# A decoder layer stack: the scalings of the last norm but one between the last block's additions, the last store in quarters

## The edit

In the last block (and only there) the sum of squares, the root and the scalings of the block before are asked for behind the second unit, not the fourth. The eight scalings, which were issued together, become four pairs, behind the additions of units 3, 4, 5 and 7. The last block's result is stored in four quarters of two feature groups each, not in two halves; the other blocks keep their halves.

```diff
--- before.py
+++ after.py
@@ -65,7 +65,13 @@
     for i, s in enumerate(order):
         for o in range(8):
             yield (name, s, o)
-            if o == 3 and i:
+            if nxt == "fin" and i == len(order) - 1:
+
+                if o == 1:
+                    yield ("nrm", nxt, order[i - 1])
+                if o in (3, 4, 5, 7):
+                    yield ("scale", order[i - 1], (3, 4, 5, 7).index(o))
+            elif o == 3 and i:
                 yield ("nrm", nxt, order[i - 1])
         yield ("sq", nxt, s)
 
@@ -824,8 +830,12 @@
 
         def ffn(f):
             for step in ffn_steps(f):
+                if step == ("nrm", "fin", ORDER_B[-2]):
+                    continue
                 if step[0] == "nrm":
                     norm_apply(*step[1:])
+                elif step[0] == "scale":
+                    norm_apply("fin", step[1], (step[2],))
                 elif step[0] == "kvn":
                     memory_norm()
                 elif step[0] == "xk":
@@ -1109,11 +1119,13 @@
         sp.wait_ge(act_copy, ("us", 4, 3))
         s.dma_start(out=nc_p.rearrange("p (g r) -> p g r", g=4), in_=uhist).then_inc(*st_st.mark("last"))
         for i in ORDER_B:
-            for half in range(2):
-                o_, i_ = x_part(i, 4 * half, 4 * half + 4)
-                sp.wait_ge(h_made, ("fin", i, 2 * half + 1))
-                s.dma_start(out=y_d[:, 8 * C0[i] + 4 * half * NS[i]:8 * C0[i] + 4 * (half + 1) * NS[i]].rearrange("p (k t) -> p k t", k=4),
-                            in_=o_).then_inc(*y_st.mark((i, half)))
+            parts = 4 if i == ORDER_B[-1] else 2
+            for part in range(parts):
+                k0, k1 = 8 * part // parts, 8 * (part + 1) // parts
+                o_, _ = x_part(i, k0, k1)
+                sp.wait_ge(h_made, ("fin", i, k1 // 2 - 1))
+                s.dma_start(out=y_d[:, 8 * C0[i] + k0 * NS[i]:8 * C0[i] + k1 * NS[i]].rearrange("p (k t) -> p k t", k=k1 - k0),
+                            in_=o_).then_inc(*y_st.mark((i, part)))
 
         s.wait_ge(kv_st.sem, kv_st.n)
         s.wait_ge(st_st.sem, st_st.n)
```

## The computation

```python
def _rms(x, g):
    xf = x.astype(jnp.float32)
    y = xf * lax.rsqrt(jnp.mean(xf * xf, axis=-1, keepdims=True) + EPS)
    return (y * g.astype(jnp.float32)).astype(x.dtype)
...
    x = _swiglu_half(x, g_ffn2, w_ffn2_in, w_ffn2_out)
...
    y_prompt = _rms(yp, g_final)
    y_sample = _rms(ys, g_final)
```

## Baseline

| | |
|---|---|
| time, median of 3 runs | 1443.1 us (1442.52 to 1444.68) |
| profiled execution, its own time | 1441.14 us |
| its span on the slowest core (core 4) | 1439.6 us |
| spans of the 8 cores | 1433.5 to 1439.6 us |
| granted TensorE clock, mean | 0.988 on core 4, to 0.993 |
| PE busy | 1386.3 us, 96% of the span |
| DVE busy | 567.2 us, 39% |
| ACT busy | 375.3 us, 26% |

### One profiled run, no edit

One profiled execution on the slowest core, in us unless ns is written; L12 is line 12 of the kernel. 1 busy time (PEld: TensorE's weight loads), 2 busy tenths in 40 slices (PEclk: granted clock), 3 DMA queues, 4 the chain that ended last, 5 costly groups with the idle time before them and its releaser, 6 DMA issues.

```text
span 1439.6 us, 21537 instructions; the slowest of 8 cores (1433.5 to 1439.6 us)
## 1 busy us (share of the span) xinstructions
PE 1386.3 (96%) x7947; PEld 738.2 (51%) x7948; DVE 567.2 (39%) x1021; ACT 375.3 (26%) x719; POOL 43.1 (3%) x85
## 2 busy tenths in 40 slices
PE   4799999999999999999999979999999999999996
PEld 1355555555555555555555545555555555555553
DVE  2423522224222257877552236732442224322265
ACT  4513021110111234444334534331001110011132
POOL 0000000000000000000001111000000000000000
PEclk9899999999999999999999999999999999999998
DMA  9711171310712203003614796221131120311024
GB/s 246 146 23 34 26 147 30 58 31 1 147 30 38 51 17 59 17 1 63 115 30 87 134 170 111 36 39 30 30 59 30 30 39 21 59 30 31 0 101 148
DMA packets 25892, 89.75 MB, mean 62 GB/s; under 512 B 3776, under 2 KB 15168, under 8 KB 19776
## 3 DMA queue, kind: packets, MB, share of 16 engines
q0 software_dynamic: 11664, 66.20, 26.3%
q1 hardware_dynamic: 13552, 22.12, 4.7%
q10 hardware_dynamic: 576, 0.07, 0.0%
HBM read 142.97 MB, written 11.60 MB: 107 GB/s over the span
## 4 chain that ended last, share of the span: by engine, by line
PE 89%; DMA 4%; DVE 3%; ACT 2%; issue 2%; DVEq 0%; ACTq 0%; POOL 0%; SPq 0%; POOLq 0%
PE ps L421 83%; PE ps L410 2%; DMA Z<-cv 2%; DMA wsl<-wts 2%; DVE hT L793 1%; PE ps L515 1%; PE ps L526 1%; DVE xT L793 1%; DMA xT<-x 1%; PE ps L450 0%; PE ps L507 0%; PE ps L557 0%; PE ps L539 0%; DVE xT L814 0%; ACT rstd L621 0%
## 5 line engine op out<-in xcount | busy, mean ns | idle before, releaser
L421 PE MATMUL ps<-hT,wsl 128*128 128x440 bf16 (+1 forms) x4800 | 905.1, 350 | 18.6 <-DVE hT L793 10.2
L421 PEld LDWEIGHTS ps<-hT,wsl 128*128 128x128 bf16 x4800 | 469.5, 98 | 439.9 <-issue 36.5
L421 PE MATMUL ps<-U,wsl 128*128 128x440 bf16 (+1 forms) x2080 | 385.6, 347 | 0.0
L858 DVE TENSOR_TENSOR U<-ps,sg 128x440 bf16<-128x440 f32 (+1 forms) x220 | 133.9, 611 | 482.4 <-PE ps L421 479.5
L421 PEld LDWEIGHTS ps<-U,wsl 128*128 128x128 bf16 x2080 | 203.3, 98 | 179.0
L652 ACT ACTIVATE sg<-ps 128x440 f32<-128x440 f32 (+1 forms) x220 | 116.7, 533 | 600.7 <-PE ps L421 593.9
L814 DVE SCALAR_TENSOR_TENSOR xT<-ps,xT 128x440 f32<-128x440 f32 (+1 forms) x240 | 143.6, 609 | 137.1 <-PE ps L421 136.4
L793 DVE SCALAR_TENSOR_TENSOR hT<-xT,gains_sb,rstd 128x440 bf16<-128x440 f32 (+1 forms) x160 | 95.2, 665 | 86.9 <-ACT rstd L623 86.9
L606 ACT ACTIVATE sq<-xT 128x880 bf16<-128x880 f32 (+1 forms) x100 | 89.3, 923 | 102.2 <-DVE xT L814 56.5
L1042 POOL DMA_DIRECT2D wsl<-wts x48 | 25.5, 531 | 1116.6 <-PE ps L421 1051.0
L410 PE MATMUL ps<-sq,ones 128*128 128x440 bf16 (+2 forms) x208 | 45.3, 356 | 13.8 <-ACT sq L606 13.4
(11 more groups left out here) (62 smaller groups left out, 315.4 us busy)
## 6 DMA issues: line engine op xcount, KB each, us to landing
wsl<-wts POOLq DMA_DIRECT2D x44, 1024.0 KB, 8.9
Z<-ck POOLq DMA_DIRECT2D x16, 512.0 KB, 6.2
Z<-cv POOLq DMA_DIRECT2D x16, 512.0 KB, 8.6
xT<-x SPq DMA_DIRECT2D x16, 440.0 KB, 16.9
y<-xT SPq DMA_DIRECT2D x8, 880.0 KB, 4.0
wsl<-wts POOLq DMA_DIRECT2D x4, 768.0 KB, 7.3
xT<-x SPq DMA_DIRECT2D x4, 416.0 KB, 7.6
y<-xT SPq DMA_DIRECT2D x2, 832.0 KB, 3.9
```

The costliest lines, as they stand in the source:

```text
L421: ins = t.matmul(b[:, 0:n], lhsT=wsl[blk % 4][:, k * 512 + col:k * 512 + col + 128], rhs=rhs[:, k, C0[s]:C0[s] + n], start=(k == 0), stop= ...
L858: v.tensor_tensor(out=U[:, jl, c0:c0 + n], in0=bank(key)[:, 0:n], in1=sg[sgs.index.get(key, 0)][:, 0:n], op=ALU.mult).then_inc(*dve_out.ma ...
```

## Expected

TensorE was taken to bound the kernel almost to the end, with the change acting in the uncovered tail: 1.7 us from earlier VectorE work plus 1.0 us from the quartered store, 2.7 us in all, giving 1440.4 us, range 1439.2 to 1442.0.

## Measured

About level: a run takes 0.22% less time than it did.

The changed kernel takes 1440.47 us in the median of 19 runs, the kernel before beside it 1443.19 us. The ratio is 0.9978 with a 95% interval of 0.9970 to 0.9986: 0.22% faster, about 3.2 us (1443.2 x 0.0022), and between 2.0 and 4.3 us by the interval. The ratio leaves out the executions in which one die ran at a lower granted clock than the other, six of the 19 after, and the medians do not; the other 13 have a median of 1440.08 us.

What follows compares the result with a forecast made beforehand.

Steps and rivals of the forecast that it cites:

- the bound of 0.2%: Whole kernel: line between faster and within; faster by over 0.2% got 0.43, within 0.2% 0.53, slower 0.04.
- both terms of the sum: Tail: 1.7 us from VectorE's earlier work and 1.0 us from storing the last block in quarters, 2.7 us in all.
- TensorE should not stall: Last column block: last squares ready at 1415.67 us, before the sum's seventh matmul wants them, so TensorE does not wait.
- The root: Last column block: the root is ready near 1417.9 us, before the fourth addition ends.
- the end of the fourth addition: Last column block, VectorE: the fourth addition ends near 1420.0 us, after the root is ready.
- The stretch of VectorE from there: After the fourth addition: six scalings of 0.60 and four additions of 0.52 us, 5.7 us, with waits 1425.9 not 1427.60.
- The last two scalings: VectorE, last column block: they fall into the wait for the root and cost nothing.
- the first part: Last column block: earlier sum of squares and spread scalings together move the tail 1.7 us forward.
- The quarters: Last store: 1.15 us of transfer leaves the end, less 0.15 us for the extra transfers, 1.0 us saved.
- the deduction: Last store: 0.15 us taken off the gain of the quarters for the extra transfers.
- The way to a slower kernel: Last store: quarters take 2.3 us each like a half, drain 3.4 us later than counted, 1444.8 us; slower 0.04.
- its own count: Last store: the forecast's drain, with quarters arriving as fast as they drain; the slow case was put 3.4 us behind it.

## Afterwards

### Why the prediction was right

The forecast was 1440.4 us, in a range of 1439.2 to 1442.0 us, and 2.7 us saved; the kernel took 1440.47 us against 1443.19 us before, ratio 0.9978 (0.9970 to 0.9986), about 3.2 us. The forecast put the gain at 0.19%, beside the bound of 0.2%, and gave 0.43 to the side above it and 0.53 to the side within; it came out at 0.22%, above, and its interval (0.14% to 0.30%) lies on both sides of the bound. The mechanism was right, and both terms of the sum were a little too small. That the time came within 0.1 us of the forecast is in part luck, since the saving was not 2.7 us but some 0.4 us more.

The main cause: on the path behind TensorE's last weighted matmul, VectorE had the eight scalings of the block before (4.79 us in one piece) standing ahead of the last four additions, which ended 2.64 us behind TensorE (1427.60 against 1424.96 us; after the change it is 0.71 us, 1429.40 against 1428.69). With the sum of squares two units earlier and the scalings in pairs between the additions, the last block's own scalings begin 1.94 us earlier (median of the eight cores, from 26.06 to 24.12 us behind a mark, the start of the sum of squares of the third of the five column blocks in order, which the change does not touch). The second cause is the store: a quarter of the last block instead of a half is left to move when the last scaling ends, and the stretch from the first of those scalings to the end went from 8.82 to 7.66 us, 1.16 us. The whole tail is 3.17 us shorter in the median (34.95 to 31.78 us; the two parts' medians make 3.10). Each cause was run by itself: spread scalings with the store in halves began the last scalings at 24.12 us and took 8.77 us from there; quarters alone began them at 26.06 us and took 7.59 us.

Point by point:

- "TensorE should not stall" for the earlier sum of squares: right. Its eight matmuls took 1.65 us before and after, though the last squares ended 0.80 us after the sum had begun (1419.40 against 1418.60).
- The root was put at 1417.9 us and the end of the fourth addition at 1420.0 us, on the clock of the kernel before: right, they came at 1417.82 and 1420.03 (1421.55 and 1423.76 less 3.73 us, by which the mark came later on the core profiled after).
- The stretch of VectorE from there, six scalings and four additions, was put at 5.7 us and took 5.72 (1423.68 to 1429.40). But the forecast added 0.2 us of waits and had it end at 1425.9; it ended at 1425.68 (1404.63 + 21.05). This term was mis-sized: 1.7 us were forecast, 1.94 measured. Scalings and additions that wait for nothing followed each other without a gap (a pair of scalings from 1423.68 to 1424.93, the addition behind it from 1424.86), and the only wait left was 0.12 us, for TensorE, at the last addition. The last two scalings were to fall into the wait for the root: right, they ended at 1430.58, and VectorE then stood idle for 1.90 us until the root was there.
- Both halves of the first part are needed. With the early sum but the scalings in one piece 0.87 us were won, with the spread scalings but the sum in its old place 1.19 us; the forecast took both in one sum and had not priced them apart.
- The quarters: 1.15 us of transfer less at the end, minus 0.15 us for more transfers, 1.0 us. This term was mis-sized too, by the deduction, of which the runs show nothing: the end was 1.16 us nearer to the start of the last scalings, by the medians (7.54 to 7.66 us in the four runs with quarters, 8.77 and 8.82 us in the two with halves), and a quarter landed in 2.7 us where a half took 3.9.
- The way to a slower kernel was four transfers that each take as long as a half, 2.3 us. It did not come about: the four quarters moved back to back at 342 to 409 GB/s. Its 3.4 us of delay hold against the halves of the kernel before (the last transfer would end 10.35 us behind the start of the last scalings and not 6.9 us), and not, as the forecast worded it, against its own count (5.75 us). The 1444.8 us that it gave for this case follow all the same, since 3.4 less 1.7 us would have been lost against the kernel before.
- The clock stood in no term. In the kernel before, three of eight cores ran the last two matmuls of the final sum of squares in 0.60 or 0.85 us, the others in 0.51 us; after, all eight in 0.51 us. In the mean over the cores that is 0.10 us more of a gain, which the medians leave out ((0.09 + 0.34 + 0.34) / 8).

The Trainium skill, DMA: Bandwidth & Descriptors, section "Anatomy of one DMA", fits a transfer by 2.0 us and its bytes at 436 GB/s, for transfers that GpSimd issues. An estimate by that page gives 3.95 us for the half (852 kB) and 2.98 us for the quarter (426 kB), and so 0.98 us saved. The traces of these stores, which SyncE issues, have 3.9 and 2.7 us, and 1.16 us off the end, and they decide. The same page's "Rules for kernel authors" advises to join many small transfers into one, and says that under 64 KB one pays mostly overhead. The pieces here are of 416 KB and leave while the next is still being made, and the runs show a gain from cutting.

### What to carry to other kernels

Look at the end of a kernel for work on an in-order engine that is not needed for the end but stands ahead of work that is: put it in small pieces between the steps of the needed work, and ask for its inputs early enough that the pieces can start. Here it paid until that engine had caught up with the one that feeds it: of the 2.06 us that the two parts gave one by one, 0.12 us were lost to the wait for TensorE. A final store can be cut finer where, as here, a piece moves in the time that the next takes to make (1.15 us each); then the end carries only the last piece. Finer than quarters, and pieces that move more slowly than they are made, were not tried.

### What the hardware showed unexpectedly

On three of the eight cores TensorE's granted clock falls to half in the tail of the kernel before while work of TensorE is still to come; in the profiled execution of the changed kernel it falls on every core only behind TensorE's last matmul, where it costs nothing. Windows of 2 us (window, length, busy us of PE, PEld, DVE, ACT and POOL with their instructions, granted clock, DMA share, GB/s), the slowest core of the kernel before, then of the changed one:

```profile
...
1426.00:1428.00 2.00, 0.26 (x2) 0.13 (x2) 1.59 (x4) 1.21 (x2) 0.00 (x0) 1.00 1.03 365
1428.00:1430.00 2.00, 0.85 (x4) 0.13 (x2) 0.00 (x0) 1.10 (x2) 0.00 (x0) 0.76 0.58 209
1430.00:1432.00 2.00, 0.00 (x0) 0.00 (x0) 1.24 (x3) 0.55 (x1) 0.00 (x0) 0.50 0.01 4
...
```

```profile
...
1430.00:1432.00 2.00, 0.51 (x2) 0.13 (x2) 0.57 (x1) 1.16 (x3) 0.00 (x0) 1.00 0.24 86
1432.00:1434.00 2.00, 0.00 (x0) 0.00 (x0) 1.53 (x3) 0.30 (x1) 0.00 (x0) 1.00 1.02 368
1434.00:1436.00 2.00, 0.00 (x0) 0.00 (x0) 2.00 (x5) 0.00 (x0) 0.00 (x0) 0.52 0.69 254
...
```

Before, the clock is 0.76 in the window that holds the last two matmuls of the final sum, and 0.50, which is 1.2 GHz, behind it; TensorE had waited 2.07 us for the squares' third quarter and 0.48 us for the fourth:

```profile
...
1427.74 0.51 PE L410 MATMUL ps<-sq,ones 128*128 128x416 bf16 x2 [2.07 <-ACT sq L606]
...
1428.73 0.60 PE L410 MATMUL ps<-sq,ones 128*128 128x416 bf16 x2 [0.48 <-ACT sq L606]
...
```

After, it is 1.00, which is 2.4 GHz, up to 1434 us, and falls when TensorE has nothing left to do; the wait for the squares is 0.79 us. With the store in quarters alone, where the waits are as before, two of the eight cores took 0.85 and 0.74 us for these matmuls. In the three other runs (the store in halves, the scalings in one piece, the sum of squares in its old place) the longest of these waits is 0.79, 1.20 and 1.54 us, and every core took 0.51 us. So it befell five of the 16 cores with a wait of 2.07 us and none of the 32 with a shorter one; what picks the five is not shown. The Trainium skill, TensorE: Matmul & The Clock Gate, section "What's actually happening", lists half rate as the idle state; the 0.50 in these windows agrees.

In the run with the scalings spread but the sum of squares in its old place, cores 4 and 5 ended 8.69 and 8.52 us behind the start of their last scalings, the other six 7.46 to 7.74. Why these two were later is not settled; it was one execution.
